# Order of the attention-row transposes, banks of the queries and places of the x1 transposes in a hybrid decoder layer on eight cores

### Which function is being tuned?

```python
h = x @ w_in + b_in                       # q | k | v | z | gate_a | gate_g
y_a = sliding_window_attention(q, k, v, sinks) @ w_br_a   # window 128, 16 heads on 4 kv heads, 64 wide
y_g = chunked_spatial_gating(gelu(z), ...) @ w_br_g       # chunks of 128
mix = sigmoid(gate_a) * y_a + sigmoid(gate_g) * y_g
x1  = layer_norm(alpha * x + mix @ w_out)
y   = layer_norm(alpha * x1 + square(relu(x1 @ w_up)) @ w_down)
# x: (4, 4096, 1024) float32; w_in 1024 x 5632; w_up 1024 x 4096
```

### What was edited?

On TensorE and on ScalarE `attn_T` comes at the beginning of its step, on TensorE behind the scores. The first eight query products take banks 0 to 7 in place of a rotation through six. The transposes of x1 for blocks 4 to 7 (`x1_T`) follow the up products 1, 3, 5 and 6 of the remaining 24, and take the bank four further on; VectorE and ScalarE follow that order.

```diff
@@ -110,6 +110,7 @@
 UNITS = [(th, hk, b) for th in range(2) for hk in range(4) for b in range(4)]
 T_ON_DVE = frozenset(t for t in range(NU) if t % 2 == 0)
 XT_ON_DVE = frozenset((2, 6, 7))
+XT_AFTER = {1: 4, 3: 5, 5: 6, 6: 7}
 Q_ON_DVE = frozenset(((1, 0), (1, 1), (2, 1), (3, 1)))
 
 
@@ -540,18 +541,18 @@
                     r.then_inc(f, 1)
 
                 for e in range(8):
-                    query(e, 0, next_bank())
+                    query(e, 0, e)
                 side = 0
                 for t in range(NU + 5):
                     if t < NU and t % 2 == 0:
                         scores(t)
+                    if t >= 5 and (t - 5) % 4 == 3:
+                        attn_T(t - 5)
                     for u in STEPS[t][0]:
                         dense(u, 6 + side)
                         side ^= 1
                     if 0 <= t - 2 < NU:
                         probs_T(t - 2)
-                    if t >= 5 and (t - 5) % 4 == 3:
-                        attn_T(t - 5)
                     for u in STEPS[t][1]:
                         dense(u, 6 + side)
                         side ^= 1
@@ -574,9 +575,8 @@
                         w = weights(g, "o", half)[:, :].rearrange("p (k n) -> p k n", k=8)
                         k8(ps[:, b + half, :], lambda k: mixT[:, th, k, bb * 128:bb * 128 + 128], lambda k: w[:, k, :], f if half else None)
 
-                def x1_T(blk):
+                def x1_T(blk, b):
                     pe.wait_ge(a_xb, g * NB + blk + 1)
-                    b = of4()
                     f = claim(("xt", g, blk), b)
                     xb = one(6 + blk % 3).bitcast(BF16)
                     XT = ps[:, b, :].bitcast(BF16).rearrange("p (e t) -> p e t", e=8)
@@ -599,18 +599,16 @@
                     if e < 4:
                         out_proj(e)
                     if e >= 3 and e < 7:
-                        x1_T(e - 3)
+                        x1_T(e - 3, of4())
                 ups = list(UPS0)
                 for blk in range(4, 8):
                     for _ in range(2):
                         up(0, *ups.pop(0), of4())
                     out_proj(blk)
-                for blk in range(4, 8):
-                    x1_T(blk)
-                    for _ in range(2):
-                        up(0, *ups.pop(0), of4())
-                for i, (fi, th) in enumerate(ups):
-                    up(0, fi, th, i % 8)
+                for i, u in enumerate(ups):
+                    up(0, *u, i % 8)
+                    if i in XT_AFTER:
+                        x1_T(XT_AFTER[i], (i + 4) % 8)
 
 
                 def down(fh, blk):
@@ -948,16 +946,13 @@
                         if j == 0 and blk > 4:
                             out_B(blk - 1)
                     out_A(blk)
-                up(0, i, *UPS0[i])
-                i += 1
-                out_B(7)
-                while i < 32:
+                for j in range(24):
                     up(0, i, *UPS0[i])
                     i += 1
-                    if i == 13:
-                        x1_T(6)
-                    if i == 15:
-                        x1_T(7)
+                    if j == 0:
+                        out_B(7)
+                    if j in XT_AFTER and XT_AFTER[j] in XT_ON_DVE:
+                        x1_T(XT_AFTER[j])
 
 
                 for blk in range(NB):
@@ -1235,17 +1230,13 @@
                         i += 1
                     if blk > 4:
                         x1_b(blk - 1)
-                for j in range(4):
-                    if j == 1:
-                        x1_b(7)
-                    if 4 + j not in XT_ON_DVE:
-                        x1_T(4 + j)
-                    for _ in range(2):
-                        square(0, i, *UPS0[i])
-                        i += 1
-                while i < 32:
+                for j in range(24):
                     square(0, i, *UPS0[i])
                     i += 1
+                    if j in XT_AFTER and XT_AFTER[j] not in XT_ON_DVE:
+                        x1_T(XT_AFTER[j])
+                    if j == 2:
+                        x1_b(7)
                 for i, (fi, th) in enumerate(UPS1):
                     square(1, i, fi, th)
                 for blk in range(NB):
```

### What did one profiled run look like?

One profiled execution on the slowest core, in us unless ns is written; L12 is line 12 of the kernel. 1 busy time (PEld: TensorE's weight loads), 2 busy tenths in 40 slices (PEclk: granted clock), 3 DMA queues, 4 the chain that ended last, 5 costly groups with the idle time before them and its releaser, 6 DMA issues.

```text
span 1063.4 us, 17090 instructions; the slowest of 8 cores (1061.0 to 1063.4 us)
## 1 busy us (share of the span) xinstructions
PE 1016.2 (96%) x5910; PEld 496.8 (47%) x5910; DVE 588.9 (55%) x1230; ACT 373.3 (35%) x579; POOL 106.9 (10%) x161
## 2 busy tenths in 40 slices
PE   9999998899999999999999999888999999999996
PEld 3455454454444444444444645444444444444443
DVE  5785666654967311344576736766476842124354
ACT  0465655541324300331124656555213331013212
POOL 4120000000110000001222000000010100000024
PEclk9999999999999999999999999999999999999998
DMA  9987252231686720883157622422447176049011
GB/s 157 183 156 116 41 81 41 41 84 58 158 155 149 126 46 1 133 145 80 69 127 138 116 40 41 80 41 54 125 99 147 30 146 115 1 71 168 1 80 79
DMA packets 20629, 98.84 MB, mean 93 GB/s; under 512 B 2369, under 2 KB 3265, under 8 KB 12098
## 3 DMA queue, kind: packets, MB, share of 16 engines
q0 software_dynamic: 13200, 73.14, 40.6%
q1 hardware_dynamic: 7346, 24.61, 6.5%
HBM read 162.50 MB, written 8.39 MB: 161 GB/s over the span
## 4 chain that ended last, share of the span: by engine, by line
PE 86%; DVE 6%; issue 4%; ACT 2%; DVEq 0%; ACTq 0%
PE ps L299 58%; PE ps L626 20%; PE ps L340 3%; DVE scr L854 2%; ACT scr L1154 1%; PE ps L506 1%; PE ps L538 1%; DVE scr L866 1%; PE ps L493 1%; PE ps L375 1%; PE ps L584 1%; PE ps L306 0%; PE ps L528 0%; DVE den L880 0%; PE ps L527 0%
## 5 line engine op out<-in xcount | busy, mean ns | idle before, releaser
L299 PE MATMUL ps<-reg,ring 128*128 128x512 bf16 x1536 | 346.5, 380 | 4.3 <-DVE reg L923 2.5
L299 PE MATMUL ps<-xT_s,ring 128*128 128x512 bf16 x1104 | 256.0, 382 | 0.0
L299 PEld LDWEIGHTS ps<-reg,ring 128*128 128x128 bf16 x1536 | 147.5, 98 | 179.8 <-issue 9.4
L626 PE MATMUL ps<-ring,reg 128*128 128x512 bf16 x992 | 214.8, 379 | 0.0
L1221 ACT ACTIVATE scr<-ps 128x512 f32<-128x512 f32 x128 | 76.2, 597 | 262.6 <-PE ps L299 262.6
L299 PEld LDWEIGHTS ps<-xT_s,ring 128*128 128x128 bf16 x1104 | 104.2, 99 | 118.0 <-issue 8.5
L930 DVE SCALAR_TENSOR_TENSOR reg<-ps,scr 128x512 bf16<-128x512 f32 x128 | 88.3, 691 | 118.2 <-ACT scr L1221 117.8
L626 PEld LDWEIGHTS ps<-ring,reg 128*128 128x128 bf16 x992 | 97.1, 98 | 117.0
L1154 ACT ACTIVATE scr<-scr,amx 128x384 bf16<-128x384 f32 x128 | 71.5, 606 | 49.1 <-DVE amx L858 44.3
L1133 ACT ACTIVATE scr<-ps,hgate 128x512 f32<-128x512 f32 x64 | 43.9, 686 | 113.0 <-PE ps L299 112.8
L1296 POOL TENSOR_TENSOR lst<-lst,mhalf 128x1 f32<-128x1 f32 x48 | 48.1, 1002 | 352.1 <-DVE lst L679 161.8
(11 more groups left out here) (119 smaller groups left out, 898.2 us busy)
## 6 DMA issues: line engine op xcount, KB each, us to landing
ring<-wst POOLq DMA_DIRECT2D x62, 1024.0 KB, 10.9
regK<-x SPq DMA_DIRECT2D x16, 512.0 KB, 5.4
y<-scr SPq DMA_DIRECT2D x15, 512.0 KB, 2.7
lnbuf<-lnrep SPq DMA_DIRECT2D x4, 1024.0 KB, 10.3
xT_s<-xt POOLq DMA_DIRECT2D x2, 1024.0 KB, 20.3
ring<-wz POOLq DMA_DIRECT2D x2, 1024.0 KB, 8.2
ring<-wz POOLq DMA_DIRECT2D x7, 256.0 KB, 16.7
xT_s<-xt POOLq DMA_DIRECT2D x7, 256.0 KB, 15.5
```

The lines of the kernel that those rows point to most:

```text
L299: r = eng.matmul(out, lhsT=lhs(k), rhs=rhs(k), start=(k == 0), stop=(k == 7))
L626: r = eng.matmul(ps[:, b + half, :], lhsT=hreg[fi // 8][:, th, fi % 8, bb * 128:bb * 128 + 128], rhs=w[:, fi % 4, half * 512:half * 512 + ...
```

### What were the times without the change?

| | before |
|---|---|
| time, median of 3 runs (lowest to highest) | 1064.87 us (1064.69 to 1064.92) |
| the profiled execution's own time / span of its slowest core | 1064.98 us / 1063.4 us |
| TensorE busy | 1016.2 us, 96% of the span |
| VectorE busy | 588.9 us, 55% |
| ScalarE busy | 373.3 us, 35% |
| GpSimd busy | 106.9 us, 10% |
| mean granted TensorE clock, the eight cores | 0.988 to 0.991 of full speed |

### Faster or slower?

Change in run time: -0.4%.

| | before | after |
|---|---|---|
| time, median (lowest of the runs) | 1064.87 us (1064.69) | 1060.95 us (1060.19) |
| ratio to before, 95% interval | | 0.996 (0.9946 to 0.9974) |
| profiled execution's own time / span of its slowest core | 1064.98 / 1063.4 us | 1060.19 / 1058.7 us |
| TensorE busy | 1016.2 us | 1014.4 us |
| spans of the eight cores | 1061.0 to 1063.4 us | 1051.3 to 1058.7 us |

The change is 3.9 us faster, 0.4%.

What follows compares the result with a forecast made beforehand. The prediction took TensorE, busy 96% of the span, to bound the kernel, so only its waits could be won; 1064.87 + 2 (move) - 2 (query banks) - 1 (x1 transposes) gave about 1064.0 us, range 1058.5 to 1068.5.

Steps and rivals of the forecast that it cites:

- a gain of over 0.2%: Whole kernel: the outcome faster by over 0.2%, chance 0.30; within 0.2% had 0.45, slower 0.25.
- The moved transposes would wait as long as before, for another engine: Attention-row transposes behind the scores: they would wait some 1.8 us for ScalarE's copy out of bank 4, as long as now.
- the step that it was worked out on: Attention step with dense product at 156.25: moved transposes wait from 159.09 to about 160.9; next dense product about 164.0, before 163.71.
- The move costs about 2 us: Attention-row transposes moved behind the scores: +2 us over 16 steps; steps with VectorE first evicting a branch product gain about 0.4.
- The slower outcome that the forecast named: Attention: VectorE's later copy delays row maxima, scores and transposes by 0.4 us in each of 14 steps; about 1069 us; slower 0.25.
- The query banks take away 2.0 us: First scores: the new banks of the queries remove their wait for the last query, 2.0 us.
- The x1 transposes save about 1 us: Second half's first product: spreading the x1 transposes gives one more transpose's time before it, about 1 of 2.5 us.

### Why was the forecast right in its mechanism and too small in its gain?

The change gained 3.9 us (1064.87 to 1060.95, ratio 0.996, interval 0.9946 to 0.9974). The main cause is the spread of the x1 transposes, which shortened the stretch they lie in by 4.0 us over the two groups; the new banks of the first query products took away 2.0 us of waits. With these two alone, the attention-row transposes put back, the kernel took 1058.05 us (ratio 0.9938, 0.9921 to 0.9954); moving the attention-row transposes, the largest part of the change and the one at the largest wait, gives 2 us of that back. The forecast was 1064.0 us, 0.9 us below before, and it gave a gain of over 0.2%, which came, a chance of 0.30: it had the sign of every term, and one size wrong. With 4 in place of 1 us for the x1 transposes its sum, 1064.87 + 2 - 2 - 4, comes to 1060.9 us; that this agrees to 0.1 us is luck, since the clock, below, moves the time by more.

**The moved transposes would wait as long as before, for another engine: right.** TensorE waited 25.2 us for VectorE's copy out of bank 4 before, and 26.6 us for ScalarE's after. The forecast said 1.8 us each time; the step that it was worked out on shows 1.77 us. The copy comes at the end of a chain: product with the values, normalise, row maxima, exponentials, copy. In the kernel before in the step worked out it took 4.5 us, from 156.25 to 160.78 us of the span, while TensorE's work from there to the scores' end took 2.85 us. Where the transposes stand among TensorE's work changes only what they catch up with. Shown: with the row maxima before the normalising, and the exponentials before the dense eviction, in the one step of four that matters, and nothing else changed, the wait fell from 26.6 to 9.6 us and the time from 1060.95 to 1042.49 us.

The Trainium skill, "Perfetto Trace Analysis", section "Optimization Strategy", says that the same gap repeating on the engine that should be saturated can mean too little SBUF or PSUM for the next tile. Here the gap repeats 14 times at a bank of PSUM that two kinds of transposes share, and yet most of it went with that bank shared as before, by an earlier start of what fills it; the section's other advice, to make the awaited dependencies start sooner, is the one these runs bear out. Whether a bank of their own would have done it too was not tried.

**The move costs about 2 us: right in size, in part by luck.** Alone it measured a ratio of 1.0018 (1.0008 to 1.0029), 1.9 us; in the changed kernel 1060.09 us with it and 1058.05 us without. At equal numbers of clock falls (below) the slowest core takes 2.6 us longer with the move in the one case and 2.7 us in the other, from the first scores to the end. It came out otherwise than step by step forecast: the step that the forecast was worked out on was to grow by 0.3 us and did not (4.5 us from the scores' end to the next dense product, 4.6 before). With the move alone the list of TensorE's waits is 1.4 us longer, in which are 1.3 us of two new waits for VectorE's normalised rows in each group's last step, which the forecast did not have; the rest of the 1.9 us is not in that list and stays open. The slower outcome that the forecast named, the row maxima delayed by VectorE's copy and the scores with them, did not come: the scores wait 0.6 us for the row maxima before and after.

**The query banks take away 2.0 us: right.** The wait of the first scores is gone, and from the first down product of the first group to the first scores of the second each core takes 252.4 in place of 253.4 us. Alone the banks measured only 0.9992 (0.9982 to 1.0003); in the profiled execution their slowest core met one fall of the clock more (below).

**The x1 transposes save about 1 us: the term that was mis-sized.** They saved 4.0 us. From the first x1 transpose to the first down product (first start and last start of each line; before, then after; L584 is the transposes, L626 and L624 the down products; the four rows are of the first group):

```profile
L584 PE MATMUL ps<-identb,scr x64: 216/219/220, 282.6 to 339.0; 128*128 128x128 bf16 x64
L626 PE MATMUL ps<-ring,reg x256: 379/379/380, 371.7 to 426.8; 128*128 128x512 bf16 x128
```

```profile
L584 PE MATMUL ps<-identb,scr x64: 219/219/219, 279.7 to 336.7; 128*128 128x128 bf16 x64
L624 PE MATMUL ps<-ring,reg x256: 379/379/379, 366.6 to 421.6; 128*128 128x512 bf16 x128
```

that is 89.1 and 86.9 us; in the second group 89.1 and 87.3 us. Of the 4.0 us, 3.3 stand in the list of waits: 1.6 for VectorE's copies and 1.7 for ScalarE's. The forecast counted the waits for VectorE's copies alone (2.5 us), and of these 1 us; it left the 1.7 us of waits for ScalarE's copy out without a reason. The timeline before shows where they lay:

```profile
333.04 1.06 ACT L1201 ACTIVATE scr<-reg 128x1024 bf16<-128x1024 f32 x1 [2.36 <-DVE reg L918]
...
334.00 1.01 ACT L1207 ACTIVATE reg<-ps 128x1024 bf16<-128x1024 bf16 x1
...
335.15 3.61 PE L299 MATMUL ps<-reg,ring 128*128 128x512 bf16 x16 [0.85 <-ACT reg L1207]
```

ScalarE's copy of block 5 (L1207) stood behind its conversion of block 7 (L1201), which waited for VectorE; the transposes of x1 and the up products shared four banks in rotation, so an up product (L299) waited for that copy. In the change each of these transposes comes one or two up products later, they use eight banks, and the conversion stands one squaring of an up product later in ScalarE's list; this wait is gone. Which of the three did it was not tried.

**What the forecast did not have: the granted clock.** In attention TensorE's clock falls now and then to half, always at one of the waits before the attention-row transposes, at 1.7 us a fall, on some cores and not on others: 4 or 5 falls a core before, 0 to 5 after. The time is that of the slowest core. Four of eight cores of the changed kernel ran 1051.3 to 1052.2 us in the profiled execution, but three had 4 or 5 falls and took 1057.2 to 1058.7 us, so the mean relief is not in the time. The banks alone and the x1 transposes alone gained less (0.9992 and 0.9981) than their waits; in the profiled execution of each the slowest core met a sixth fall. Why one core falls and another does not behind the same wait stays open: it was not tried.

The Trainium skill, "TensorE: Matmul & The Clock Gate", section "What's actually happening", names two states of the gate, half and full clock; the windows of 1 us looked at in the changed kernel agree, with 0.50 and 1.00 and only a mixture, 0.80, at the edge.

### What carries over to other kernels?

A wait that ends with another engine's copy can be the end of a chain: before moving the waiting instruction, find where the chain starts and how much of the engine's own work lies between, at the new place too; here the move only exchanged the releaser, and starting the chain earlier on the other engines was worth 18 us. Small waits in other stages, each at a bank or an order of evictions, gave 6.8 us together, where the move at the largest wait gave nothing; and a view of waits by line needs the timeline to tell where they lie. Parts of a change that are timed alone on several cores can add up badly when the clock's falls on the slowest core differ by one; count them before an interaction is looked for.

### What was not expected of the hardware?

The clock's falls come in one size, 1.7 us of lost time, and cores with the same program differ in their number by up to five within one execution (0 and 5 in the changed kernel, spans 1051.3 and 1058.7 us). On all eight cores, before and after, each of them began between 0.6 us ahead of and 1.4 us behind the end of a wait of 1.96 to 2.27 us before the attention-row transposes, and none at the shorter waits of 1.60 us (40 before) or 1.77 us (64 after). Not every long wait brought one: a core has 7 of them before and 6 after. Yet the length of the wait alone does not decide it: with the chain started earlier these waits are 0.9 us at most, and the 0 to 2 falls a core that are left, 7 in all, came behind those of 0.89 us.
